# Merge stage of a hybrid encoder block: two branch units placed ahead of the second sum of squares, and the row copies moved from VectorE to ScalarE

### What does this kernel compute?

```python
y = gate[:, :, 0] * (o_sb @ w_o[:SB_WIDTH]) + gate[:, :, 1] * (o_dn @ w_o[SB_WIDTH:])
x = x + y
x = x + memory_cross_attention(rmsnorm(x, g_xattn[l]), rmsnorm(mem, g_mem[l]),
                               xa_wq[l], xa_wkv[l], xa_wo[l])
hf = rmsnorm(x, g_ffn[l]).reshape(b * s, d)
idx, wts = hierarchical_route(hf, w_grp[l], b_grp[l], w_exp[l], b_exp[l])
```

### What was edited?

TensorE and VectorE now do branch units 14 and 15 of the next block together, right after the `wo` products and ahead of `ss2`; before, unit 14 stood behind the row transposes and unit 15 behind the logits. The eight row copies into `x2n` go from VectorE to ScalarE, behind the reciprocal root. ScalarE then makes the eight squares of the next block, and only then copies the logits out of PSUM; before, these squares stood at the head of the next block, behind that copy. VectorE adds all seven partial sums of these squares at the end of a block; before, the seventh was at the head of the next.

```diff
@@ TensorE
                         last.then_inc(s["wo_mm"], 1)
+                    next_units(14, 2)
                     pe.wait_ge(s["sum2"], i * (KD - 1) + (KD - 1))
                     nc.tensor.matmul(b[2][:, :], ones, sq[:, 0, :], start=True, stop=True).then_inc(s["ss2"], 1)
...
                         last.then_inc(s["nat_mm"], 1)
-                    next_units(14, 1)
                     for k in range(KD):
                         pe.wait_ge(s["h2"], i * KD + k + 1)
                         last = nc.tensor.matmul(b[7][0:NR, :], w_r[:, k, :], hT[:, k, :], start=(k == 0), stop=(k == KD - 1))
                     last.then_inc(s["lg_mm"], 1)
-                    next_units(15, 1)
                     pe.wait_ge(s["rT_ok"], i + 1)
                     pe.wait_ge(s["lgT_ok"], i + 1)
@@ ScalarE
-                def body(i):
+                def squares(i):
                     for m in range(KD):
                         act.wait_ge(s["x_add"], i * KD + (m + 1))
-                        act.wait_ge(s["ss2"], i)
+                        if m == 0 and not isinstance(i, int):
+                            act.wait_ge(s["ss2"], i)
                         nc.scalar.activation(sq[:, m, :], xm[:, m, :], ACT.Square).then_inc(s["sq1"], 1)
+
+                def body(i, more):
                     act.wait_ge(s["ss1"], i + 1)
...
                     nc.scalar.activation(rT[:, :], rB[R_ROW:R_ROW + 1, :], ACT.Copy).then_inc(s["rT_ok"], 1)
+                    for n in range(2 * TB):
+                        j, half = n // 2, n % 2
+                        if half == 0:
+                            act.wait_ge(x2_out[j % 2], i * 32 + 16 * (j // 2))
+                        act.wait_ge(s["nat_mm"], i * (2 * TB) + (n + 1))
+                        nc.scalar.activation(x2n[j % 2][:, half * BLK:(half + 1) * BLK], b[3 + n % 4][:, :], ACT.Copy).then_inc(s["nat_ok"], 1)
+                    if more:
+                        squares(i + 1)
                     act.wait_ge(s["lg_mm"], i + 1)
                     nc.scalar.activation(lgT[:, :], b[7][0:NR, :], ACT.Copy).then_inc(s["lgT_ok"], 1)
 
-                with act.Fori(0, NBLK) as i:
-                    body(i)
+                squares(0)
+                with act.Fori(0, NBLK - 1) as i:
+                    body(i, more=True)
+                body(NBLK - 1, more=False)
@@ VectorE
-                    add_squares(i, 1, KD - 1)
                     dve.wait_ge(s["r1"], i + 1)
...
                     add_squares(i, 2, KD - 1)
-                    for n in range(2 * TB):
-                        j, half = n // 2, n % 2
-                        if half == 0:
-                            dve.wait_ge(x2_out[j % 2], i * 32 + 16 * (j // 2))
-                        dve.wait_ge(s["nat_mm"], i * (2 * TB) + (n + 1))
-                        nc.vector.tensor_copy(x2n[j % 2][:, half * BLK:(half + 1) * BLK], b[3 + n % 4][:, :]).then_inc(s["nat_ok"], 1)
-                    next_units(14, 1)
+                    next_units(14, 2)
                     dve.wait_ge(s["r2"], i + 1)
...
                     for m in range(KD):
                         nc.vector.scalar_tensor_tensor(hT[:, m, :], xT[:, m, :], gf[:, m:m + 1], rB[:, :],
                                                        ALU.mult, ALU.mult).then_inc(s["h2"], 1)
-                    next_units(15, 1)
-                    for m in range(1, KD - 1) if more else ():
+                    for m in range(1, KD) if more else ():
                         add_squares(i + 1, 1, m)
...
                 for unit in range(2 * KD):
                     gated(0, unit)
-                for m in range(1, KD - 1):
+                for m in range(1, KD):
                     add_squares(0, 1, m)
```

### What did one profiled run look like?

How to read it: one execution, slowest core, us unless ns; L and a number is a source line. 1 busy time by engine, 2 the same in 40 slices (tenths; PEclk the granted TensorE clock), 3 DMA queues, 4 the chain that set the end, 5 groups by cost and what they waited for, 6 DMA issues and landing times. The chain is left out here.

```text
span 3801.7 us, 48814 instructions
## 1 busy us (share of the span) xinstructions
PE 3346.7 (88%) x15584; PEld 2482.3 (65%) x15584; DVE 2019.3 (53%) x2880; ACT 1739.9 (46%) x3295; POOL 859.9 (23%) x779
## 2 busy tenths in 40 slices
PE   6999999999969888988898798997669999999990
PEld 5777888888858777877787543443256666666660
DVE  5454100000038888888888334344476666676656
ACT  4453110100137767676767312222146666565647
POOL 5111111111124444444444121111001111111110
PEclk8999999999979899999999899998779999999995
DMA  6212222222231221112110523021237776797958
GB/s 188 67 61 72 78 83 66 67 83 66 74 86 31 48 60 43 37 47 61 43 37 19 188 81 111 17 94 44 101 127 277 250 276 240 249 340 253 352 186 356
DMA packets 243113, 471.09 MB, mean 124 GB/s; under 512 B 25728, under 2 KB 104576, under 8 KB 234624
## 3 DMA queue, kind: packets, MB, share of 16 engines
q1 hardware_dynamic: 224224, 400.27, 31.6%
q0 software_dynamic: 18720, 68.54, 4.8%
HBM read 365.89 MB, written 102.89 MB: 123 GB/s over the span
## 5 line engine op out<-in xcount | busy, mean ns | idle before, releaser
L1083 POOL TENSOR_TENSOR C_att<-C_sig,C_prod 128x512 f32<-128x512 f32 (+2 forms) x320 | 349.7, 1098 | 481.3 <-DVE C_prod L1149 242.5
L351 PE MATMUL B_bank_acc<-h_h_hi,B_w_hi 128*128 128x512 f32 x1376 | 371.4, 392 | 0.0
L351 PE MATMUL B_bank_acc<-h_h_hi,B_w_lo 128*128 128x512 f32 x1376 | 368.1, 390 | 0.0
L351 PE MATMUL B_bank_acc<-h_h_lo,B_w_hi 128*128 128x512 f32 x1376 | 368.0, 389 | 0.0
L1255 DVE TENSOR_SCALAR C_nil<-all_const 128x128 fp32r<-128x128 f32 x1 | 0.7, 708 | 691.1 <-PEq L78 691.1
L2069 DVE SCALAR_TENSOR_TENSOR G_gl<-w_wg,G_gf,G_gh 128x512 fp32r<-128x512 f32 x360 | 243.3, 748 | 233.6 <-PE G_bank_g L2150 146.8
L508 ACT ACTIVATE B_cols_area<-B_bank_acc 128x512 f32<-128x512 f32 x128 | 66.1, 605 | 616.4 <-PE B_bank_acc L351 616.4
L2017 ACT ACTIVATE G_gh<-w_wg,G_gf 128x512 fp32r<-128x512 f32 x360 | 226.9, 711 | 200.3 <-PE G_bank_g L2146 105.4
L2177 PE MATMUL G_bank_y<-w_wd,G_aT 128*128 128x512 f32 x704 | 309.5, 593 | 0.0
L351 PEld LDWEIGHTS B_bank_acc<-h_h_hi,B_w_hi 128*128 128x128 f32 x1376 | 258.4, 188 | 56.9 <-issue 3.8
L351 PEld LDWEIGHTS B_bank_acc<-h_h_lo,B_w_hi 128*128 128x128 f32 x1376 | 258.4, 188 | 53.7
(11 more groups left out here) (334 smaller groups left out, 6565.4 us busy)
## 6 DMA issues: line engine op xcount, KB each, us to landing
w_wg<-in_we_gate_dram SPq DMA_DIRECT2D x64, 1024.0 KB, 7.1
w_wu<-in_we_up_dram SPq DMA_DIRECT2D x64, 1024.0 KB, 7.0
w_wd<-in_we_down_dram SPq DMA_DIRECT2D x32, 2048.0 KB, 10.7
proj_d<-B_cols_area SPq DMA_DIRECT2D x44, 1024.0 KB, 4.3
B_w<-in_w_in_dram SPq DMA_DIRECT2D x44, 512.0 KB, 4.7
E_gates<-proj_d SPq DMA_DIRECT2D x16, 1024.0 KB, 8.3
H_y<-y_d SPq DMA_DIRECT2D x16, 1024.0 KB, 20.6
C_d_qkvT<-proj_d SPq DMA_DIRECT2D x16, 768.0 KB, 5.1
```

What stands on the lines that cost most here:

```text
L351: last = nc.tensor.matmul(acc[s][j][:, :], x[s][:, k, :], y[:, k, j * BLK:(j + 1) * BLK], start=(k == 0 and n == 0), stop=(k == KD - 1 and ...
L1083: nc.gpsimd.tensor_tensor(att[s % NATT][:, first:BLK], sig[s % NSIG][:, first:BLK], prod[s % NPROD][:, first + 1:BLK + 1], ALU.mult).then_ ...
```

### How fast was the old version?

| | |
|---|---|
| median of 3 runs | 3805.03 us (3802.85 to 3805.5) |
| profiled execution, own time | 3803.4 us |
| profiled execution, span | 3801.7 us |
| mean granted TensorE clock | 0.94 of full speed |
| TensorE busy | 3346.7 us (88%) |
| VectorE busy | 2019.3 us (53%) |
| ScalarE busy | 1739.9 us (46%) |
| GpSimd busy | 859.9 us (23%) |
| one ScalarE copy of 128x512 out of PSUM | 597 ns (`E_qT` and `E_aT` in this stage) |
| one VectorE copy of 128x512 out of PSUM | 686 ns (`E_x2n`) |
| one ScalarE square of 128x512 | 621 ns (`E_sq` from `E_xm`) |

### Faster or slower?

The edit saved 0.54% of the run time.

The changed kernel takes 3782.24 us (median of 5 runs, 3780.13 to 3784.31), against 3802.85 us for the kernel before on the same chip: ratio 0.9946, 95% interval 0.9935 to 0.9958, about 20.6 us less. The profiled execution has a span of 3778.4 us; the granted clock of TensorE is 0.94 over the span, as before.

A forecast was written before the change was run, and what follows sets the result against it. The prediction took TensorE to bound the merge stage, idling only where blocks turn. Its terms, 3 x 10.5 + 4 - 10, gave about 26 us less: 3779 us, range 3768 to 3791.

The forecast's parts named there:

- three times 10.5 us: At the three turns between blocks: removed TensorE waits and slow matmuls were to save about 10.5 us each.
- 4 for the last block: In the last block: VectorE makes hT while ScalarE copies, so its longest wait of 4.1 us goes.
- new wait for `oT_in`: In two turns: TensorE wants oT_in at about 2359, before it lands, and waits 4 to 6 us in each.
- 43.3 less 32.5: First turn, end of wo products to end of first two units: 43.3 us before, some 32.5 us after.
- the load's 8.1 us: Loading oT_in at the turn: 8.1 us alone, issued about 2352, sharing the queues with 2 MB of gates.
- the slow matmuls behind the old wait: Two groups behind the wait for the next block's sum: 2.08 and 8.70 us, 1.2 and 7.0 at full clock.
- The way to a slower kernel: In every turn: ScalarE's chain delays the turn by over 10 us and oT_in likewise; about 3815 us, chance of slower 0.02.

### Why was the prediction right in direction and size, and where its terms missed?

The forecast was 3779 us (3768 to 3791), about 26 us less; measured were 3782.24 us, 20.6 us less, in the range.

A branch unit is four matmuls on TensorE and a product on VectorE for a later block's merge, placed between the work of the present block. A turn is the stretch on TensorE from the end of one block's `wo` products to the start of the next block's query projection; there are three. The tail is what the last block has in its place, up to the small transposes that turn its logits. `oT_in` is the buffer of 2 MB that the two units at the end of a turn are the first to read after it is loaded anew; the third turn has no such units and loads none.

**Main cause, as it was found.** The place of branch unit 15 set the length of a turn. In the first three blocks TensorE idled only where one block turns into the next, and most of that was a wait of 7.6 us for the next block's sum of squares. In the kernel before, unit 15 of the next block stood behind the logits on TensorE, so it ended at about 2359.8 us. Two things needed it. Its own product, GpSimd's additions and the eighth square follow it as a chain. And VectorE, which takes its work in program order, could begin the partial sums of the other squares only behind that unit's product. These are the rows of the kernel before, all engines:

```profile
2359.86 0.69 DVE L1627 TENSOR_TENSOR E_gates<-E_bank_b,E_gates 128x512 f32<-128x512 f32 x1 [6.14 <-PE E_bank_b L1421]
2360.47 6.20 DVE L1633 TENSOR_TENSOR E_sq<-E_sq 128x512 f32<-128x512 f32 x6
2360.69 1.57 POOL L1596 TENSOR_TENSOR E_gates<-E_gates 128x512 f32<-128x512 f32 x1 [15.98 <-DVE E_gates L1627]
2362.41 1.53 POOL L1603 TENSOR_TENSOR E_xm<-E_xm,E_gates 128x512 f32<-128x512 f32 x1
2363.97 0.63 ACT L1542 ACTIVATE E_sq<-E_xm 128x512 f32<-128x512 f32 x1 [3.38 <-POOL E_xm L1603]
...
2366.93 0.68 DVE L1633 TENSOR_TENSOR E_sq<-E_sq 128x512 f32<-128x512 f32 x1
```

The eighth square ends at 2364.6, so by the chain alone the last partial sum could end at 2365.3 at the earliest (an estimate from these rows); it ended at 2367.6, 2.3 us later, because of the sums that VectorE had begun so late. No run tells the two effects apart; both go when the unit comes earlier.

With both units ahead of the second sum of squares, the sums run while TensorE does the logits. These are the rows of the changed kernel:

```profile
2351.67 4.27 ACT L1542 ACTIVATE E_sq<-E_xm 128x512 f32<-128x512 f32 x8
...
2352.94 5.05 DVE L1645 TENSOR_TENSOR E_sq<-E_sq 128x512 f32<-128x512 f32 x7 [0.56 <-ACT E_sq L1542]
```

They end at 2358.0 instead of 2367.6. That the place of the units is what shortens the turns is shown by putting the two units alone back, with the row copies and the squares left as changed: the kernel then took 3800.4 us, a ratio of 0.999 to the kernel before, and its three turns were 43.0, 41.7 and 36.9 us, against 43.2, 41.2 and 37.1 before the change and 40.0, 39.9 and 26.9 with it. So 14.7 us of the gain need the units. The shares of the parts overlap and do not add up: with the units early, the third turn lost 4.3 us when the squares alone went back and 1.8 us when the row copies alone did. A kernel with the units moved and nothing else was not run. The other 6.0 us come from the last block and from another part, the row copies on ScalarE, which let VectorE make hT while the copies run: with the copies alone back on VectorE the tail was 21.6 us again instead of 15.9.

**The sum of the forecast.** It was three times 10.5 us, plus 4 for the last block, minus 10 for a new wait for `oT_in`. With the new wait taken out, the three turns gained 11.0, 8.3 and 10.2 us; the last block gained 6.0, and the waits took 14.8. The misses partly cancel.

**The turn without a load: right in its number, partly by luck.** The forecast took 10.5 us off each turn by removing waits and slow matmuls. The third turn, which loads no `oT_in`, went from 37.1 to 26.9 us, 10.2 less. But the 10.5 us were worked out on the first turn (its terms, 43.3 less 32.5, even give 10.8), which ends with two branch units. 1.6 us were to come from these units running at full clock, and the third turn has none. Up to the end of the next block's sum the forecast's terms give 25.4 us, against 34.8 before the change, which is 9.4 less; the third turn took 24.6, so the measured gain lies nearer to 10.5 than the reasoning had earned. The third turn on TensorE, two rows before the change and two after it:

```profile
2630.08 2.08 PE L1461 MATMUL E_bank_b<-E_sq,all_const 128*128 128x512 f32 x2 [7.59 <-DVE E_sq L1633]
2634.47 16.27 PE L1468 MATMUL E_bank_b<-E_hT,E_wq 128*128 128x512 f32 x32 [2.32 <-DVE E_hT L1660]
...
2616.01 2.08 PE L1461 MATMUL E_bank_b<-E_sq,all_const 128*128 128x512 f32 x2 [1.09 <-DVE E_sq L1645]
2620.41 16.81 PE L1468 MATMUL E_bank_b<-E_hT,E_wq 128*128 128x512 f32 x32 [2.32 <-DVE E_hT L1671]
```

The wait for the sum went from 7.59 to 1.09 us, but its two matmuls stay slow at 2.08 us, where the forecast had 1.3. The early squares, which the forecast counted into the same sum, matter here too: with them alone put back the turn was 31.2 us.

**The new wait for oT_in: seen, but too small.** The forecast said that TensorE would want `oT_in` before it lands, and gave this 4 to 6 us in two turns. It was 7.8 and 7.0 us. The mis-sized term is the landing time: the forecast took the load's 8.1 us, a share for 2 MB of gates and an issue at about 2352. In the trace SyncE issues it at 2353.97, behind the first 2 MB of gates, with 2 MB more right behind it, since by then the units are done; the two loads take 12.5 us in the median. Issued ahead of the gates they took 8.9 us in the median, the waits were 2.2 and 0.9 us, and the kernel took 3771.8 us. Issued ahead of the row stores, where the buffer is already free, the load caused no wait at all, and the kernel took 3771.3 us.

**What the wait does to the clock: left out.** The forecast counted the slow matmuls behind the old wait (8.70 us for 16) as gained in all three turns. In the two turns that have such matmuls they are still slow: 8.68 and 9.41 us instead of 7.03, 1.7 and 2.4 us. The windows view of the changed kernel shows it (stretch, its length, busy us and instructions of each engine, then TensorE's granted clock as a share of full speed, DMA share, GB/s):

```profile
2359.00:2367.00 8.00, 0.21 (x2) 0.05 (x1) 5.39 (x8) 1.32 (x2) 0.00 (x0) 0.55 1.04 387
2367.00:2371.00 4.00, 4.00 (x6) 1.85 (x7) 0.00 (x0) 0.00 (x0) 0.00 (x0) 0.61 0.99 368
2371.00:2376.00 5.00, 5.00 (x13) 2.18 (x12) 1.01 (x2) 0.00 (x0) 0.00 (x0) 1.00 0.01 5
```

TensorE idles for nearly 8 us, the granted clock of that stretch is 0.55, near the lower of its two levels (1.2 of 2.4 GHz), and it is still 0.61 in the next 4 us of full work; then it is back. The Trainium skill, "TensorE: Matmul & The Clock Gate", section "What's actually happening", says that the slow state of 1.2 GHz is the default and that activity releases the 2.4 GHz. This trace agrees, with 0.55 in the idle stretch and 1.00 from 2371 us on. The new wait is not the whole reason: with `oT_in` loaded ahead of the stores there was none, and the 16 matmuls took 7.90 and 7.52 us; with waits of 2.2 and 0.9 us they took 9.72 and 9.36. How much of the slow clock each wait brings is not shown. All through the wait the DMA engines were busy (387 GB/s), so at that point TensorE waited for bytes of a load issued 13 us earlier.

**The last block: 4 us forecast, 6.0 measured.** The 4.1 us wait for hT, the scaled rows that the logits are made from, went, and with it the slow clock behind it: its logits take 7.06 us instead of 8.64.

**The second turn was shorter from the start.** The forecast took the first turn (43.2 us) for all three. The second was 41.2 us before the change, since its transposes and first units ran at a higher clock (3.90 and 8.17 us, against 5.15 and 8.70; the granted clock in the transposes was 1.00, against 0.70). So there was 2 us less to gain, and it gained 1.3 us.

**The way to a slower kernel**, as the forecast had it, was a chain of ScalarE's copies, squares and logits' copy that would hold up the turn by over 10 us. That chain holds it up by 1.5 us ahead of the small transposes, and the transposes of the rows wait 1.0 us for the first copy.

### What carries over to other kernels?

When work is moved ahead to fill a wait, look also at what stood behind it in the other engines' queues: here the gain of a turn was far more than the 3 us wait that the two units fill (10.2 us where nothing else stood in the way), because everything that needed unit 15, or stood behind its product on VectorE, came earlier with it. Then ask which load the earlier end now reaches: a buffer that becomes free late in one engine's program is reloaded by a queue that is busy with stores and other loads, and the order of issue decides who waits. Moving that one load ahead of the gates, which nobody needs yet, brought the whole gain from 20.6 to about 31 us by the ratios.

### What did the runs show of the hardware?

Transfers of SyncE's queue go by their order of issue more than I had expected. The 2 MB of `oT_in` took 12.5 us in the median of two loads between the gates and 8.9 us ahead of them, and the gates then took 13.7 us instead of 11.2; put ahead of the row stores `oT_in` took 8.2 us, and the first stores then held ScalarE up for 4.8 us instead of 1.9. The Trainium skill, "DMA: Bandwidth & Descriptors", section "Queues, rings and completion order", says that each DMA engine takes up the descriptors of one such queue in ring order. These runs agree, with the landing times above.

VectorE's additions of two tiles take longer beside GpSimd's: six took 6.20 us in the kernel before while GpSimd was adding for 3.10 us of that stretch, and seven took 5.05 us in the changed kernel, where GpSimd had finished. With the two units put back, seven took 6.92 us, again with 3.10 us of GpSimd's additions beside them. That the two engines get in each other's way was not tried by itself.
